# Spreading steps at an even rate from block 44, lookups in 16-bit words, and sparse columns copied by ScalarE

### Which function is being tuned?

```python
def _peer(h, w_q, keys1, keys2, u, v):
    q = (h @ w_q).reshape(b, n, PEER_HEADS, PEER_D_KEY)
    s1 = einsum('bnhd,kd->bnhk', q[..., :half], keys1)
    s2 = einsum('bnhd,kd->bnhk', q[..., half:], keys2)
    v1, i1 = lax.top_k(s1, PEER_TOPK)              # 16 of 128
    v2, i2 = lax.top_k(s2, PEER_TOPK)
    cand = (v1[..., :, None] + v2[..., None, :]).reshape(b, n, PEER_HEADS, PEER_TOPK * PEER_TOPK)
    top_v, top_i = lax.top_k(cand, PEER_TOPK)
    e1 = jnp.take_along_axis(i1, top_i // PEER_TOPK, axis=-1)
    e2 = jnp.take_along_axis(i2, top_i % PEER_TOPK, axis=-1)
    ids = e1 * PEER_N_KEYS + e2
    wts = jax.nn.softmax(top_v, axis=-1)
    ...
        ue = jnp.take(u, idx, axis=0)
        act = jnp.einsum('td,tkd->tk', hx, ue)
        coef = w * jax.nn.gelu(act, approximate=False)
        ve = jnp.take(v, idx, axis=0)
        return jnp.einsum('tk,tkd->td', coef, ve)
```

### Which lines change?

It does the following. The spreading and the softmax begin four blocks earlier (`PART_A` 48 to 44, so `EXP_AT` 43 to 39). The 40 steps of the regular tokens lie evenly over blocks 44 to 105, where they were in seven of every eight blocks from 48 to 93; the other 8 begin at block 110, not 111. VectorE's rows come at an even rate between block 44 and `FEW_GELU` (70 rows over the odd blocks), and the rest evenly behind it. Rows of the search are gathered one block earlier (`due`). A lookup is done with 16-bit numbers in one piece of 2048 elements per operation, not in two of 1024 in 32 bits. In V, ScalarE copies the sparse columns into `coef`, which VectorE did before, and in odd V blocks one row is taken ahead of the remainders.

```diff
@@ -94,11 +94,12 @@
 TOK_STEP = 8
 STEPS = ND // TOK_STEP
 FEW_STEP = NU // TOK_STEP
-PART_A = 48
+PART_A = 44
 EXP_AT = PART_A - 5
 REST_DVE = PART_A + 2
-PART_END = PART_A + FEW_STEP // 7 * 8 + FEW_STEP % 7
-FEW_AT = 111
+PART_SPAN = 62
+PART_END = PART_A + PART_SPAN
+FEW_AT = 110
 
 CHUNK = 64
 CHUNK_STEPS = CHUNK // TOK_STEP
@@ -121,19 +122,24 @@
 W_SCALE = 2.0 ** 14
 
 
+def share(count, i, n):
+
+    return (i + 1) * count // n - i * count // n
+
+
 def spreads_after(b):
 
     if FEW_AT <= b < FEW_AT + STEPS - FEW_STEP:
         return FEW_STEP + b - FEW_AT
-    if not PART_A <= b < PART_END or (b - PART_A) % 8 == 7:
+    if not PART_A <= b < PART_END or share(FEW_STEP, b - PART_A, PART_SPAN) == 0:
         return None
-    return (b - PART_A) // 8 * 7 + (b - PART_A) % 8
+    return (b - PART_A + 1) * FEW_STEP // PART_SPAN - 1
 
 
 IN_QUERIES = 4
 POOL_QUERIES = 7
 SEARCH_ROWS = ((0,) * 7, (0,) * 7, (2,) * 6 + (1,), (2,) * 6 + (1,))
-SEARCH_AT = ((17, 13), (30, 13))
+SEARCH_AT = ((15, 11), (27, 11))
 EARLY_ROWS = 2
 FIRST_ROWS = sum(map(sum, SEARCH_ROWS)) + EARLY_ROWS
 FEW_FROM = FIRST_ROWS + 6
@@ -145,11 +151,6 @@
 MIX_V = V_ACT_END + 2
 
 
-def share(count, i, n):
-
-    return (i + 1) * count // n - i * count // n
-
-
 def expert_block(v):
 
     return EB - RES + v if v < RES else v - RES
@@ -163,13 +164,10 @@
         return share(V_ACT, b - EB, V_ACT_END) if b < EB + V_ACT_END else 0
     if b % 2 == 0:
         return 0
-    if b < PART_END:
-        return 3 if spreads_after(b) is None else 2
-    if spreads_after(b) is not None:
-        return 2
-    early = sum(act_rows(i) for i in range(PART_A, PART_END)) + STEPS - FEW_STEP
-    places = [i for i in range(PART_END | 1, EB, 2) if spreads_after(i) is None]
-    return share(U_ROWS - V_ACT - FIRST_ROWS - early, places.index(b), len(places))
+    places = [range(PART_A | 1, FEW_GELU, 2), range(FEW_GELU | 1, EB, 2)]
+    counts = [FEW_FROM + FEW_J - FIRST_ROWS, U_ROWS - V_ACT - FEW_FROM - FEW_J]
+    late = b >= FEW_GELU
+    return share(counts[late], places[late].index(b), len(places[late]))
 
 
 def v_rows(b):
@@ -231,7 +229,7 @@
     used += [PART_A] * EARLY_ROWS + [b for b in range(PART_A, EB + V_ACT_END) for _ in range(act_rows(b))]
     first = []
     for k in range(U_ROWS):
-        due = 13 + 6 * k // 5 if k < FIRST_ROWS else max(first[-1], used[k] - 5)
+        due = 12 + 6 * k // 5 if k < FIRST_ROWS else max(first[-1], used[k] - 5)
         behind = row_behind(k)
         first.append(due if behind is None else max(due, used[behind] + (3 if k < FIRST_ROWS else 2)))
     assert first == sorted(first)
@@ -342,7 +340,9 @@
 
         raw = at("raw", rD, [RAW, D])
         blk_raw = [at(f"blk_raw{i}", (rD, rD + 4 * K, rC, rC + 4 * K)[i], [D]) for i in range(U_RING)]
-        tif = at("tif", rB + 10 * K, [2, PH, TOPK])
+        key_of = at("key_of", rB + 10 * K, [2, PH, TOPK], F16)
+        place = at("place", rB + 11 * K, [2, PICKS, 2], F16)
+        hit = at("hit", rJ + 4 * K, [PICKS, TOPK], F16)
         g_buf = at("g_buf", rD + 8 * K, [G_BUFS, NU])
         row_at = (rH, rJ, rJ + 12 * K, rD + 12 * K, rC + 8 * K, rC + 12 * K, rJ + 8 * K, rE + 22 * K, rE + 26 * K)
         rows = [at(f"rows{i}", row_at[i], [D]) for i in range(G_EARLY)]
@@ -430,11 +430,11 @@
         pos_rows = small("pos_rows", [2, P])
         chunk_dec = small("chunk_dec", [2, PAIRS])
         iota_b = small("iota_b", [P], F16)
-        iota_k = small("iota_k", [TOPK])
+        iota_k = small("iota_k", [TOPK], F16)
 
         mask_at = small_at[0]
         mask = small("mask", [HEADS, P])
-        row_start = small("row_start", [TOPK])
+        row_start = small("row_start", [TOPK], F16)
         low_bits = small("low_bits", [1], U32)
         cp = small("cp", [PICKS], U32)
         sm = small("sm", [TB * PH])
@@ -462,12 +462,16 @@
         y_banks = ps[:].rearrange("p (t h) n -> p t (h n)", h=2)
         wide = y_banks[:, TB - 1, :]
         few_wide = y_banks[:, 2, :]
-        eq = ps[:, 2:4, :].rearrange("p b n -> p (b n)").rearrange("p (h k a) -> p h k a", h=PH // 2, k=TOPK)
         cp_at = ps[:, 4, :].bitcast(U32).rearrange("p (r k) -> p r k", r=4)
         at_f32 = ps[:, 4, :].rearrange("p (r h k) -> p r h k", r=4, h=PH)
-        cpf = ps[:, 5, 0:2 * PICKS].rearrange("p (r k) -> p r k", r=2)
+        cpf = ps[:, 5, 0:PICKS]
+        second_key = ps[:, 4, 0:PICKS]
+        mark_words = ps[:, 5, PICKS:PICKS + TOPK].bitcast(U32)
+        marks = ps[:, 5, PICKS:PICKS + TOPK].bitcast(F16).rearrange("p (r i) -> p r i", r=2)
+        key_words = ps[:, 5, 0:PICKS].bitcast(U32)
+        keys_at = ps[:, 5, 0:PICKS].bitcast(F16).rearrange("p (r h i) -> p r h i", r=2, h=PH)
         ids_of = ps[:, 5, 2 * PICKS:4 * PICKS].rearrange("p (r h k) -> p r h k", r=2, h=PH)
-        sums_of = ps[:, 3, 0:TB * PH]
+        sums_of = ps[:, 5, 0:TB * PH]
 
 
         cols_in, ident_ld, x_in, cx_in = sem("cols_in"), sem("ident_ld"), sem("x_in"), sem("cx_in")
@@ -589,8 +593,8 @@
         parts = 3 * KC
         late_parts = KC
         per_first = 5 * (1 + 2 * PH)
-        per_rest = 5 + 5 * (1 + PH) + 5 + 6 + 1 + 4 * 3 + 1
-        search_steps = PH * 5 * (1 + 2 * IN_QUERIES) + (TB - IN_QUERIES) * per_first + TB * per_rest
+        per_rest = 5 + 5 * (1 + PH) + 5 + 10 + 2 * 3
+        search_steps = PH * 5 * (1 + 2 * IN_QUERIES) + (TB - IN_QUERIES) * per_first + TB * per_rest + 4
 
         def part_group(i):
 
@@ -827,8 +831,9 @@
             for b in range(PART_A, 2 * EB):
                 if b < EB:
                     if b % 2 and u_by_pool(b + 2):
-                        if b < PART_END or spreads_after(b) is not None:
-                            pool.wait_ge(oh_done, max(q for q in map(spreads_after, (b - 1, b)) if q is not None) + 1)
+                        spread_behind = [q for q in map(spreads_after, (b - 1, b)) if q is not None]
+                        if spread_behind:
+                            pool.wait_ge(oh_done, max(spread_behind) + 1)
                         else:
                             pool.wait_ge(*rest_of_u(b - 1))
                         rest(b + 2)
@@ -1168,6 +1173,13 @@
                 else:
                     act.wait_ge(v_mm, b - V_RING + 1)
                 act.activation(vs_hi[b % V_RING][:], blk_raw[b % U_RING][:], ACT.Copy).then_inc(v_hi, 1)
+                if b == 0:
+                    act.wait_ge(w_evac, 2 * STEPS)
+                if b >= 2:
+
+                    act.wait_ge(coef_l, b - 1)
+                act.activation(coef[:, b % 2, NU:ND], w_stage[:, 1, expert_block(b), :], ACT.Copy).then_inc(coef_r, 1)
+                act.wait_ge(coef_r, 2 * b + 1)
                 act.wait_ge(coef_done, b + 1)
                 act.activation(coef_hi[:, b % V_RING, :], coef[:, b % 2, :], ACT.Copy).then_inc(coef_r, 1)
 
@@ -1751,27 +1763,30 @@
                                        ALU.logical_shift_right))
                 step(dve.tensor_tensor(cp_at[:, 0, :], cp[:], cp_at[:, 3, :], ALU.bitwise_and))
                 top_of = at_f32[:, 1, :, 0]
-                step(dve.tensor_copy(cpf[:, 0, :], cp[:]), False)
-                step(dve.tensor_copy(cpf[:, 1, :], cp_at[:, 0, :]), False)
+                step(dve.tensor_copy(cpf, cp[:]), False)
+                step(dve.tensor_copy(place[:, 1, :, :], cp_at[:, 0, :].unsqueeze(2).broadcast_to([P, PICKS, 2])), False)
                 step(dve.tensor_copy(top_of, first[:, :, 0]), False)
                 step(dve.tensor_copy(ids_of, ti[k][:]))
-                step(dve.tensor_copy(tif[:, 1, :, :], ids_of[:, 1, :, :]), False)
-                step(dve.tensor_copy(tif[:, 0, :, 0:1], ids_of[:, 0, :, 0:1]), False)
-                step(dve.tensor_tensor(tif[:, 0, :, 1:TOPK], ids_of[:, 0, :, 1:TOPK], ti[k][:, 0, :, 0:TOPK - 1],
+                step(dve.tensor_copy(place[:, 0, :, :], cpf.unsqueeze(2).broadcast_to([P, PICKS, 2])), False)
+                step(dve.tensor_copy(key_of[:, 1, :, :], ids_of[:, 1, :, :]), False)
+                step(dve.tensor_copy(key_of[:, 0, :, 0:1], ids_of[:, 0, :, 0:1]), False)
+                step(dve.tensor_tensor(key_of[:, 0, :, 1:TOPK], ids_of[:, 0, :, 1:TOPK], ti[k][:, 0, :, 0:TOPK - 1],
                                        ALU.subtract), False)
                 step(dve.tensor_tensor(picks[:, 2, tb, :].rearrange("p (h k) -> p h k", h=PH), first,
                                        top_of.unsqueeze(2).broadcast_to([P, PH, TOPK]), ALU.subtract))
+                step(dve.tensor_scalar(key_words, key_of[:].rearrange("p r h i -> p (r h i)").bitcast(U32), 0, None,
+                                       ALU.bitwise_or))
                 for half in range(2):
-                    for g in range(2):
-                        heads, of = slice(g * PH // 2, (g + 1) * PH // 2), slice(g * PICKS // 2, (g + 1) * PICKS // 2)
-                        by_pick = eq.rearrange("p h k a -> p (h k) a")
-                        shape = [P, PICKS // 2, TOPK]
```

(52 more changed lines are left out.)

### What does the profiler show before the change?

One profiled execution on the slowest core, in us unless ns is written; L12 is line 12 of the kernel. 1 busy time (PEld: TensorE's weight loads), 2 busy tenths in 40 slices (PEclk: granted clock), 3 DMA queues, 4 the chain that ended last, 5 costly groups with the idle time before them and its releaser, 6 DMA issues.

```text
span 1424.1 us, 22569 instructions
## 1 busy us (share of the span) xinstructions
PE 1396.8 (98%) x8225; PEld 1227.4 (86%) x8225; DVE 1204.0 (85%) x2671; ACT 586.9 (41%) x888; POOL 774.1 (54%) x541
## 2 busy tenths in 40 slices
PE   8999999999999999999999999999999999999998
PEld 4888877788899999999999999788888888888886
DVE  5787869767899979999996797888888888898987
ACT  4433144633434434555554443443433333333333
POOL 0230100014569996655657855487876776777760
PEclk9999999999999999999999999999999999999999
DMA  9872333225369998899999979999999999999993
GB/s 376 308 276 90 119 134 102 61 74 165 98 209 330 322 318 283 297 392 388 382 404 387 396 295 359 399 413 416 418 416 369 390 410 402 407 403 406 414 401 152
DMA packets 165061, 440.82 MB, mean 310 GB/s; under 512 B 14832, under 2 KB 63728, under 8 KB 164976
## 3 DMA queue, kind: packets, MB, share of 16 engines
q1 hardware_dynamic: 74048, 195.52, 37.2%
q0 software_dynamic: 51264, 186.67, 34.1%
q10 hardware_dynamic: 39664, 57.58, 10.8%
HBM read 398.40 MB, written 41.29 MB: 309 GB/s over the span
## 4 chain that ended last, share of the span: by engine, by line
PE 74%; DVE 10%; DMA 8%; ACT 3%; POOL 2%; issue 2%; SPq 1%; another core or an unknown queue 0%; ACTq 0%; DVEq 0%; POOLq 0%
PE ps L1979 23%; PE ps L1980 23%; PE ps L1981 23%; DMA blk_raw<-u_t 5%; DVE rows L1730 2%; PE ps L2386 1%; DMA rows<-u_nat,ids 1%; DVE ws_lo L1891 1%; DMA ada_w<-w_ada 1%; ACT ws_hi L1116 1%; PE ps L2325 1%; DMA rows<-u_nat,few_row_ids 1%; POOL rows L788 1%; PE ps L1996 1%; DVE one_plain L1855 0%
## 5 line engine op out<-in xcount | busy, mean ns | idle before, releaser
L1979 PE MATMUL ps<-vs_hi,coef_hi 128*128 128x512 f32 x768 | 299.0, 389 | 2.0 <-DVE coef_lo L1936 2.0
L1980 PE MATMUL ps<-vs_lo,coef_hi 128*128 128x512 f32 x768 | 298.8, 389 | 0.0
L1981 PE MATMUL ps<-vs_hi,coef_lo 128*128 128x512 f32 x768 | 298.8, 389 | 0.0
L1979 PE MATMUL ps<-hT_hi,ws_hi 128*128 128x320 f32 (+1 forms) x832 | 275.0, 331 | 3.6 <-DVE ws_lo L1891 2.3
L1981 PE MATMUL ps<-hT_hi,ws_lo 128*128 128x320 f32 (+1 forms) x832 | 269.9, 324 | 0.0
L1980 PE MATMUL ps<-hT_lo,ws_hi 128*128 128x320 f32 (+1 forms) x832 | 269.9, 324 | 0.0
L1730 DVE CUSTOM_DVE_ANT_0 rows<-rows,ps 128x1024 f32<-128x1024 f32 x192 | 226.4, 1215 | 26.5 <-DMA rows<-u_nat,ids 15.3
L823 POOL TENSOR_TENSOR vs_lo<-blk_raw,vs_hi 128x1024 fp32r<-128x1024 f32 x60 | 144.8, 2413 | 84.1 <-DVE coef_lo L1936 83.8
L788 POOL DMA_INDIRECT rows<-u_nat,ids x128 | 144.4, 1128 | 56.4 <-DVE sp_act L1730 26.7
L1170 ACT ACTIVATE vs_hi<-blk_raw 128x1024 fp32r<-128x1024 f32 x128 | 135.0, 1055 | 92.5 <-PE ps L1981 83.1
L1979 PEld LDWEIGHTS ps<-vs_hi,coef_hi 128*128 128x128 f32 x768 | 144.1, 188 | 32.8 <-DVE coef_lo L1936 2.8
(11 more groups left out here) (359 smaller groups left out, 2695.3 us busy)
## 6 DMA issues: line engine op xcount, KB each, us to landing
blk_raw<-u_t SPq DMA_DIRECT2D x128, 512.0 KB
blk_raw<-v_nat SPq DMA_DIRECT2D x128, 512.0 KB
g_dram<-g_buf ACTq DMA_DIRECT2D x124, 160.0 KB
grp_g<-g_dram ACTq DMA_DIRECT2D x31, 640.0 KB
w_dram<-w_stage SPq DMA_DIRECT2D x32, 512.0 KB
grp_w<-w_dram ACTq DMA_DIRECT2D x31, 512.0 KB
part_w<-w_ada POOLq DMA_DIRECT2D x24, 512.0 KB, 6.0
raw<-w_in SPq DMA_DIRECT2D x20, 512.0 KB, 6.2
```

What stands on the lines that cost most here:

```text
L1979: pe.matmul(o, lh, rh, start=start, stop=False, skip_group_check=True)
L1980: pe.matmul(o, lh, rl, start=False, stop=False, skip_group_check=True)
L1981: return pe.matmul(o, ll, rh, start=False, stop=stop, skip_group_check=True)
```

### What were the times without the change?

| | |
|---|---|
| median of 3 runs | 1423.77 us (1423.36 to 1425.74) |
| the profiled execution, its span | 1424.1 us |
| TensorE matmul busy | 1396.8 us (98%) |
| TensorE's waits from 380 us on, five kinds in all | 10.4 us |
| VectorE busy | 1204.0 us (85%) |
| Pool busy | 774.1 us (54%) |
| ScalarE busy | 586.9 us (41%) |
| DMA | 440.82 MB, mean 310 GB/s |

### What did the forecast say?

TensorE, nearly always busy from the first U block on, was taken as the bound, so only its idle time could be given back. 14.3 us more wait less 4 us gained made +10.3 us: 1434 us, range 1417 to 1440.

### Faster or slower?

Slower: a run takes 0.89% more time than it did.

| | before | after |
|---|---|---|
| median of 6 runs | 1426.12 us (1423.36 to 1432.68) | 1439.30 us (1436.49 to 1441.23) |
| span of the profiled execution | 1424.1 us | 1439.4 us |
| TensorE's waits from 380 us on | 10.4 us | 20.3 us |

The changed kernel is slower by 0.9%: the ratio of the times is 1.0089, with a 95% interval of 1.0068 to 1.0109. The three runs that gave 1423.77 us ahead of the change lay at the low end of what the kernel before does; twenty runs of it, taken beside the experiments, have a median of 1426.93 us (1422.00 to 1432.72).

The account below looks back on a forecast made before the run.

Parts of the forecast that it names:

- The wait: TensorE before block 42: waits 16.7 us for the softmax instead of 2.4, 14.3 us more.
- What holds row 25: Row 25's gather, behind block 42's remainder at about 522.4 us, lands at 528.7; the row is used by 529.9.
- from the exponential to the next rounding: ScalarE: block 44's rounding starts 3.0 us after the exponential, at about 533.2 us.
- the gather's landing: Gathers of search rows: a row lands 6.25 us after its issue, row 27 at 543.1 us.
- The shorter lookups: VectorE: lookups fall from sixteen to eight triples, yet row 25 is used by 529.9 us however short they become.
- The gain elsewhere: TensorE's idle time apart from the softmax, 8.0 us: half is given back, 4 us.

### Why was the prediction right, and where its steps were off?

The prediction said 1434 us (1417 to 1440), slower by 10.3 us; measured were 1439.3 us, slower by 13.2 us between the medians. The main cause is the one it named: the softmax, needed four blocks earlier, waits for gathered rows of the search. In the changed kernel TensorE stood for 17.5 us at that place, before for 2.4 us. With only the last row's gather moved one block ahead the wait was 8.3 us and the kernel took 1430.7 us; with a row gathered behind every block the wait was gone and it took 1419.7 us. The rows are numbered from 0; rows 25, 26 and 27 are the last three that VectorE takes ahead of the softmax.

- **The wait: right in its chain and close in size.** Forecast were 16.7 us, measured 17.5. The exponential in ScalarE's iteration 39 holds back block 44's rounding, Pool's remainder waits for that, and row 27's gather stands behind the remainder. VectorE idled 9.1 us for this one row.
- **What holds row 25: wrong.** The exponential waits for row 25, and the prediction let that row be taken as soon as it lands and be done at 529.9 us. In the trace VectorE did not wait for row 25; it waited for row 22 (landed at 517.6) and then had 17.2 us of work up to row 25 at 534.8, with two lookups of 4.7 us in it. The execution was 3.0 us behind that of before at this point, for a reason outside the change; without that row 25 was done at 533.0, 3.1 us later than forecast. Two other terms were too long and made up for most of it: from the exponential to the next rounding 1.6 us instead of 3.0, and the gather's landing 5.3 us instead of 6.25. That the wait came out within 0.8 us is in part luck.
- **The shorter lookups: only partly right.** The prediction had them not show at all. Ahead of row 22 they did not bring the rows sooner, as the gathers keep their pace, five behind every six blocks, whether VectorE is ready or not: all lookups together shrank by 21.1 us, and VectorE's wait for rows grew by 19.0 us (9.1 us of it is row 27's); with the same lookups and a row gathered behind every block that wait was 7.0 us instead of 26.7. But the last two lookups lie behind row 22, and there they did show: from row 22 to row 25 VectorE took 17.2 us, and 22.0 us in the kernel before, from whose chain these two lines are:

```profile
518.17 1.22 DVE rows L1730
...
540.12 1.22 DVE rows L1730
```

- **The gain elsewhere: 5.2 us instead of 4.** The other waits of TensorE fell from 8.0 to 2.8 us, above all those for ScalarE's copies in the spreading (3.5 to 0.3 us). With the start alone put back to block 48 the kernel took 1421.9 us, 5.0 us less than the kernel before beside it.
- **The term that was left out: the clock behind the wait.** The sum took a wait at its length. After it TensorE went on at 0.50 of its clock for some 6 us more, which cost 3.1 us (889.7 us from the transposes of the weights to the end, 886.6 us where there was no wait).

The forecast fell short by 2.9 us. The wait (0.8 us more), the gain elsewhere (1.2 us more) and the clock (3.1 us) make 2.7 us of that. The runs of the changed kernel scatter by more (1436.5 to 1441.2 us), so how closely this closes says little.

The lookups themselves, in the kernel before (two of four lines) and in the changed one (busy us, mean ns):

```profile
L1772 DVE TENSOR_TENSOR ps<-ps,tif 128x1024 f32<-128x1024 f32 x16 | 19.7, 1232 | 0.6
L1774 DVE TENSOR_REDUCE picks<-ps 128x64 f32<-128x1024 f32 x16 | 19.6, 1224 | 0.6
```

```profile
L1789 DVE TENSOR_REDUCE picks<-hit 128x128 f32<-128x2048 f16 x8 | 18.3, 2286 | 0.3
L1787 DVE TENSOR_TENSOR hit<-hit,ps 128x2048 f16<-128x2048 f16 x8 | 9.8, 1222 | 0.3
L1783 DVE TENSOR_TENSOR hit<-place,ps 128x2048 f16<-128x2048 f16 x8 | 9.8, 1220 | 0.2
```

An operation on two tensors of 2048 16-bit elements takes 1.22 us, as long as one of 1024 32-bit elements before; the reduction gains nothing, 2.29 us for twice the elements. One lookup (three operations, of which there were six before) takes 4.7 us instead of 7.4. The Trainium skill (VectorE: DVE Perf Modes, section "The perf-mode tier table") has `tensor_reduce` at 1x, one element per cycle, whatever the type, and the trace agrees with its 2286 ns for 2048 elements of 16 bits and 1224 ns for 1024 of 32. The same table of the Trainium skill puts a `tensor_tensor` with an operand in PSUM at that slow rate too; here one operand lay in PSUM and the operation took 1222 ns, little more than half of the 2286 ns, so for these 16-bit operands the measurement decides against that entry.

### What carries over to other kernels?

When a deadline is moved ahead, move ahead everything that feeds it: here the softmax moved by four blocks and its gathers by one, and much of the time that the shortened arithmetic gave back went into waiting for rows (26.7 us instead of 7.7). Follow the last datum through each engine's program order, since a wait in one engine's queue (the exponential on ScalarE) also holds the work behind it that another engine needs to fetch that datum. Count a long wait of TensorE as its length and the slow stretch behind it (here 17.5 and 3.1 us).

### What did the hardware show beside it?

TensorE came back at half its clock after the wait of 17.5 us, and also after the one of 8.3 us that was left with row 27 gathered a block earlier. There the granted clock was 0.50 from 536 to 540 us, with the work resuming at 539.2, and 0.65 from 540 to 544. The shorter wait cost about 2.4 us behind it: 891.7 us from the transposes to the end, less the 886.6 us of the kernel without the wait, less the 2.7 us by which its other waits were longer. The longer one cost 3.1 us, so in these two runs the price grew little with the length of the wait. In the kernel before, the wait of 2.4 us at the same place left the granted clock at 1.00.

The clock also fell amid short waits, and not in every execution. In the stretch from 200 to 220 us, which the change does not touch, TensorE is idle for 3.0 us in the kernel before and in the changed one alike, in waits of at most 1.4 us; the lines of both (before first; length, busy time of PE, PEld, DVE, ACT and POOL, granted clock, DMA share, GB/s) show a granted clock of 1.00 and of 0.83:

```profile
200.00:220.00 20.00, 17.02 (x157) 12.86 (x155) 14.28 (x18) 7.10 (x11) 0.00 (x0) 1.00 0.28 106
```

```profile
200.00:220.00 20.00, 17.02 (x137) 14.00 (x135) 11.39 (x15) 5.31 (x8) 0.00 (x0) 0.83 0.29 106
```

In the execution with 0.83 block 42's rounding starts 3.0 us later (521.72 instead of 518.70). With row 27 gathered a block earlier, and with the start put back to block 48, the clock was 0.91 there and the rounding 1.8 us late (520.47 and 520.51). With a row gathered behind every block it was 1.00, and the rounding started at 518.51. That the runs of one kernel scatter by several us may come from this: of the twenty runs of the kernel before, the three above 1430 us have a mean granted clock of 0.996, and the five at 0.999 or 1.000 took 1422.0 to 1426.0 us. Where in those runs the clock was low is not shown.
